# Expert weights of a PEER layer brought in by pairs of blocks instead of one by one

## The chip, the cores and the metric

One NeuronCore of one Trainium2 chip. The metric is the device time of one execution in microseconds (us), as the median over the runs; lower is better. The kernel is written straight against the engines: PE (matrix multiply), DVE (vector), ACT (scalar/activation), POOL and SP, each with its own instruction stream, ordered among themselves only by semaphores.

## The reference, cut to what matters

One encoder layer is applied to 768 tokens (512 of a prompt, 256 of a sample): RMSNorm, one input projection, differential attention beside a bidirectional mLSTM, an output projection, then the PEER layer, a gated per-layer embedding, and a last RMSNorm. The change lies in PEER, which has 16,384 experts of one neuron each:

```python
idx = (e1 * N_KEYS + e2)            # 8 heads x 16 experts per token
def block(args):
    xb, ib, gb = args
    a = einsum('td,tkd->tk', xb, u[ib])
    act = gelu(a) * gb
    return einsum('tk,tkd->td', act, v[ib])
```

`u` and `v` are (16384, 1024) in float32.

## The kernel before

The 768 tokens are six tiles of 128. For the four prompt tiles (512 tokens) PEER is computed densely: all 16,384 experts, in 128 blocks of 128, against all 512 tokens ("up"), the result through GELU and out to memory, later multiplied by a gate matrix that is zero where an expert was not chosen, and taken through `v` ("down"). For the two sample tiles the chosen rows are gathered one by one: 256 gathers of 512 KB from `u`, each with one dot product on DVE (L1632), and 256 from `v`, each with one multiply-add (L1647).

The up phase runs n from 0 to 127. Each engine has its own loop over n; the streams meet only in semaphores.

- **SP** loads block n of `uT` (512 KB, float32, 128 x 1024) into `uf[n % 4]`, L550, after the split of block n - 4.
- **ACT** turns it into bfloat16, `uh[n % 4]` (`cast_u`, L1208), after the matmuls of block n - 4 (`up_done`). In its loop, pass n is: cast block n + 3, GELU of block n (L1275) and its store to `scr_gelu`, evacuation of a finished gate unit (L1286), and the ACT share of the search.
- **DVE** takes the difference, `ul = uf - uh`, also in bfloat16 (`split_u`, L1542), after that cast. Its pass n is: split block n + 2; the "tables" of a token tile if it is due (L1622 to L1625); one-hot matrices of a gate unit if due (`build`, L1706 to L1710); then the planned background: search steps of the top-k (L1564 to L1604) and dot products for gathered rows.
- **PE**, `up(n)` (L950), waits for split n and for GELU n - 2 (the PSUM bank), and issues 24 bf16 matmuls of 128x512: `uh*xh`, `uh*xl`, `ul*xh` for eight chunks. After it come the 16 small matmuls of a gate unit whose slot is below n (L962).

A gate unit covers 8 tokens. The slots of the 16 units of token tile t start at n = 14 + 28t and lie at offsets 0, 1, 3, 5, 7, 8, 10, 12, 14, 15, 17, 19, 21, 22, 24 and 26. At n = 14 + 28t PE first transposes the tile's tables (`turn_tables`, L970), and DVE waits for that before it copies them (L1622). The search for tile t + 1 is spread over the 28 passes of tile t; its first 14 passes (n = 0 to 13) hold the search of tile 0. What the plan puts in a pass is fixed by `plan_up` and does not change.

The gathers run on POOL (L646) through a ring of row buffers; a gather waits until the dot product has released its place. After the up phase SP loads blocks of `v` (2 MB, L555): `load_v(0)` early, `load_v(1)` only after `u_split` has reached 128, since its buffer lies over `uf`.

`uh` and `ul` of a block lie next to each other, 512 words each, block after block, so that four blocks fill 4096 words without a gap.

Of the kernel before, what the change touches and what calls it, by code (L numbers as in the profile page):

```python
# [21 lines left out]
ALU = mybir.AluOpType  # L22
ACT = mybir.ActivationFunctionType
# [7 lines left out]
DC = D // P  # L31
# [11 lines left out]
NK = 128  # L43
# [30 lines left out]
def norms_before(k, event):  # L74
    earlier = NORMS[:NORMS.index(k)]
    tiles = sum(NORM_TILES[e] for e in earlier)
    return {"ssq": tiles, "var": tiles, "rstd": tiles, "hn": tiles, "trans": 2 * tiles, "hT": 2 * tiles}[event]
# [78 lines left out]
def unit_slot(u):  # L156
    t, j = divmod(u, P // TU)
    return FIRST + TILE_SLOTS * t + TILE_SLOTS * j // (P // TU)
# [38 lines left out]
def hymba_layer(nc, x_a, x_b, pT_a, pT_b, norm_mix, w_in, gate_w, gate_b, conv_w, lambda_qk, attn_gain,  # L197
# [3 lines left out]
    with ctx:  # L201
# [3 lines left out]
        def sem(name):  # L205
            return ctx.enter_context(nc.semaphore(name))
# [4 lines left out]
        def view(at, *dims):  # L211
            n = 1
            for d in dims:
                n *= d
            assert at + n <= WORDS, (at, dims)
            v = arena[:, at:at + n]
            if len(dims) == 2:
                return v.rearrange("p (a b) -> p a b", a=dims[0])
            if len(dims) == 3:
                return v.rearrange("p (a b c) -> p a b c", a=dims[0], b=dims[1])  # L220
            return v

        def halves(at, n, *dims):

            v = arena[:, at:at + n].bitcast(BF16)
            if len(dims) == 2:
                return v.rearrange("p (a b) -> p a b", a=dims[0])
            if len(dims) == 3:
                return v.rearrange("p (a b c) -> p a b c", a=dims[0], b=dims[1])
            return v  # L230
# [65 lines left out]
        uf = view(MT_AT, 4, DC * NK)  # L296
        UB_AT = VM_AT
        uh = [halves(UB_AT + i * 1024, 512, DC, NK) for i in range(4)]
        ul = [halves(UB_AT + i * 1024 + 512, 512, DC, NK) for i in range(4)]
        assert UB_AT + 4096 <= AV_AT  # L300
        oh = arena[:, HT_AT:HT_AT + 4096].bitcast(BF16).rearrange(
            "p (s a t n u) -> p s a t n u", s=2, a=4, t=TU // 2, u=2)
# [137 lines left out]
        u_ready = [sem(f"u_ready{i}") for i in range(4)]  # L440
        uh_done, u_split, up_done, gelu_done = sem("uh_done"), sem("u_split"), sem("up_done"), sem("gelu_done")
# [61 lines left out]
        def _(sp):  # L503
# [40 lines left out]
                for n in range(first + NIN + 2, first + PER_SEQ):  # L544
                    load_block(n)

            for n in range(NK):
                if n >= 4:
                    sp.wait_ge(u_split, n - 3)
                sp.dma_start(uf[:, n % 4], uT[n]).then_inc(u_ready[n % 4], 16)  # L550

            def load_v(g):
                if g >= 2:
# [464 lines left out]
        def _(act):  # L1018
            a = nc.scalar

            def norm(k, tiles, scratch, loaded=0, ready=None):
                def root(i):
                    act.wait_ge(N["var"], norms_before(k, "var") + i + 1)
                    c = slice(tiles[i], tiles[i] + 1)
                    a.activation(rstd[:, c], var[:, c], ACT.Sqrt).then_inc(N["rstd"], 1)

                for i, t in enumerate(tiles):
                    if loaded:
                        act.wait_ge(x_ready[t], loaded)
                    if ready:  # L1030
                        act.wait_ge(ready[0], ready[1] + i * ready[2])
                    if i >= 1:
                        act.wait_ge(N["ssq"], norms_before(k, "ssq") + i)
                    a.activation(scratch, X[:, t], ACT.Square, accum_out=ssq[:, t:t + 1]).then_inc(N["ssq"], 1)
                    if i >= 1:
                        root(i - 1)
                root(len(tiles) - 1)
# [134 lines left out]
            def queries(s):  # L1172
                q, t0, nt = Q[s], FIRST_TILE[s], TILES[s]
                k = "ffn" + s

                def take_scores(h):
                    act.wait_ge(q["ps_done"], h + 1)
                    if h >= 2:
                        act.wait_ge(score_out[s][h % 2], 16 * (h // 2))
                    a.activation(sst[s][:, h % 2], ps[:, 6 + h % 2, 0:nt * P].rearrange("p (t n) -> p t n", t=nt),  # L1180
                                 ACT.Copy).then_inc(q["ps_copied"], 1)

                norm(k, range(t0, t0 + nt), junk, ready=(q["out_added"], nt + 1, 1))
                norm_copies(k, nt, hT[s])
                for h in range(2 * PH):
                    act.wait_ge(q["pq_done"], h + 1)
                    if h >= 2:
                        act.wait_ge(q["ps_done"], h - 1)
                    elif h == 0:
                        act.wait_ge(subk_ready, 16 * (1 + ORDER.index(s)))  # L1190
                    a.activation(qT[s][:, h % 2], ps[:, 2 + h % 2, 0:nt * P], ACT.Copy).then_inc(q["pq_copied"], 1)
                    if h >= 1:
                        take_scores(h - 1)
                    if h == 1 and s == "A":
                        act.wait_ge(N["hT"], norms_before(k, "hT") + 2 * nt)
                        a.activation(xh, hT[s], ACT.Copy).then_inc(x_split, 1)
                    if h == 2 * PH - 2 and s == "A":
                        for n in range(2):
                            cast_u(n)
                take_scores(2 * PH - 1)  # L1200

            def cast_u(n):
                act.wait_ge(u_ready[n % 4], 16 * (n // 4 + 1))
                if n < 2:
                    act.wait_ge(row_used, WIDE)
                if n >= 4:
                    act.wait_ge(up_done, n - 3)
                a.activation(uh[n % 4], uf[:, n % 4].rearrange("p (c n) -> p c n", c=DC), ACT.Copy).then_inc(uh_done, 1)  # L1208

            def load_scores(i):  # L1210
                if i == 0 or i == 2:
# [59 lines left out]
            def gelu(n):  # L1271
                if n >= 2:
                    act.wait_ge(ga_out[n % 2], 16 * (n // 2))
                act.wait_ge(up_done, n + 1)
                a.activation(gst_a[:, n % 2], ps[:, n % 2, :], ACT.Gelu).then_inc(gelu_done, 1)  # L1275
                act.wait_ge(gelu_done, n + 1)
                act.dma_start(scr_a[n], gst_a[:, n % 2]).then_inc(ga_out[n % 2], 16)
# [14 lines left out]

            act.wait_ge(x_split, 2)
            load_scores(2)
            cast_u(2)
            units = 0
            for n in range(NK):
                if n + 3 < NK:
                    cast_u(n + 3)
                gelu(n)  # L1300
                while units < UNITS and unit_slot(units) < n:
                    evacuate(units)
                    units += 1
                background(UP_PLAN[n])
# [37 lines left out]
        def _(dve):  # L1342
            v = nc.vector
# [192 lines left out]
                        variance("ffn" + s, range(t0, t0 + nt), g - nt - 1)  # L1536
                    fill("out", g)

            def split_u(n):
                dve.wait_ge(uh_done, n + 1)  # L1540
                x = uf[:, n % 4].rearrange("p (c n) -> p c n", c=DC)
                v.tensor_tensor(ul[n % 4], x, uh[n % 4], ALU.subtract).then_inc(u_split, 1)  # L1542

            def queries(s, fill):
                q, t0, nt = Q[s], FIRST_TILE[s], TILES[s]
                k = "ffn" + s
                tiles = range(t0, t0 + nt)
                for i in range(2):
                    scaled(k, tiles, i, wbc, 2 + ORDER.index(s), norm_out[k]) if i < nt - 1 else None
                variance(k, tiles, nt - 1)  # L1550
                for i in range(min(2, nt - 1), nt):
                    scaled(k, tiles, i, wbc, 2 + ORDER.index(s), norm_out[k])
                for h in range(2 * PH):
                    if h == 2 and s == "A":
                        dve.wait_ge(x_split, 1)
                        v.tensor_tensor(xl, hT[s], xh, ALU.subtract).then_inc(x_split, 1)
                    fill("wq", h)
                if s == "A":
                    for n in range(2):
                        split_u(n)  # L1560


            def top16(vals, inds, x):
# [147 lines left out]

            units = 0
            for n in range(NK):
                if n + 2 < NK:
                    split_u(n + 2)
                tables = [step for step in UP_PLAN[n] if step[0] == "tables"]
                background(tables)
                while units < UNITS and unit_slot(units) <= n:
                    build(units)
                    units += 1  # L1720
                background([step for step in UP_PLAN[n] if step[0] != "tables"])
# [32 lines left out]
            for o in range(2 * ND):  # L1754
                t, half = divmod(o, 2)
                x = X[:, t, half * 512:half * 512 + 512]
# [5 lines left out]
            for g in range(2 * NT):  # L1762
# [5 lines left out]
                x = X[:, t, 512 * i:512 * i + 512]  # L1768
# [49 lines left out]
```

## Time and profile before

| what | us |
|---|---|
| median of 3 runs | 2637.7 |
| lowest, highest | 2620.75, 2647.01 |
| the profiled execution, device time | 2638.31 |
| its span in the trace | 2636.6 |
| up phase in the trace | 858 to 1642 |
| down phase in the trace | 1642 to 2487 |

Times in the rows below count from the start of the span. What a row says of one execution is that of the profiled one, which lies 0.6 us from the median.

### The profile page before, as it was taken

What the parts mean: (1) busy time and instruction counts of PE and PEld (TensorE: products, weight loads), DVE (VectorE), ACT (ScalarE), POOL (GpSimd) and SP (SyncE); (2) the same over time, 40 slices, a digit from 0 to 9 for tenths busy, and PEclk for the clock granted to TensorE, in tenths of its full rate; (3) what the DMA queues carried; (4) which work ended last, traced back from release to release, by engine and by line L of the source; (5) the groups of instructions that cost most, each with busy time, mean ns of one, the idle gap of its engine ahead of it and who ended that gap; (6) DMA issues with size and microseconds to landing.
All of it is one profiled execution on the core that took longest, in us unless ns stands there. A gap on an engine that the chain in (4) does not pass through costs nothing.

```text
span 2636.6 us, 27146 instructions
## 1 busy us (share of the span) xinstructions
PE 2319.6 (88%) x9992; PEld 1138.0 (43%) x9992; DVE 1853.5 (70%) x3509; ACT 786.5 (30%) x1218; POOL 773.7 (29%) x616
## 2 busy tenths in 40 slices
PE   6989998887899889999998999688888889798796
PEld 4446643445355335454454454233333333333342
DVE  2350197778646789999999987677677777777512
ACT  3241112117022234444444544222222222222211
POOL 0000101211656013223232444344344444444100
PEclk9989998988999989999999999899989999999898
DMA  4323313223879548687777999998989999899401
GB/s 159 128 77 119 132 65 111 74 83 122 292 248 365 185 145 309 235 316 279 279 275 266 333 365 369 360 349 305 339 298 349 319 331 325 323 332 326 147 8 48
DMA packets 238932, 625.40 MB, mean 237 GB/s; under 512 B 17616, under 2 KB 83536, under 8 KB 231632
## 3 DMA queue, kind: packets, MB, share of 16 engines
q1 hardware_dynamic: 141424, 275.49, 29.9%
q0 software_dynamic: 75776, 274.76, 29.2%
q10 hardware_dynamic: 21600, 73.41, 7.1%
q8 instruction: 80, 1.31, 0.2%
q14 instruction: 52, 0.43, 0.0%
HBM read 547.05 MB, written 76.55 MB: 237 GB/s over the span
## 4 chain that ended last, share of the span: by engine, by line
DVE 34%; PE 32%; DMA 26%; issue 3%; ACT 2%; POOL 2%; SPq 1%; DVEq 0%; ACTq 0%
PE ps L709 20%; DMA arena<-scr_gates 16%; DVE arena L1632 5%; DVE arena L1542 4%; DMA arena<-peer_v,pk 4%; DMA arena<-peer_u,pk 4%; DVE arena L1647 3%; PE ps L810 3%; DVE arena L1739 3%; DVE arena L1710 2%; PE ps L995 2%; PE ps L950 2%; DVE pk L1568 2%; DVE pk L1565 2%; POOL arena L646 2%
## 5 line engine op out<-in xcount | busy, mean ns | idle before, releaser
L995 PE MATMUL ps<-arena 128*128 128x512 bf16 x3072 | 709.7, 395 | 134.9 <-DVE arena L1734 134.9
L950 PE MATMUL ps<-arena 128*128 128x512 bf16 x3072 | 688.9, 384 | 24.0 <-DVE arena L1542 17.6
L646 POOL DMA_INDIRECT arena<-peer_u,pk x256 | 361.3, 1411 | 692.0 <-DVE pk L1632 627.2
L709 PE MATMUL ps<-arena 128*128 128x512 f32 (+2 forms) x1552 | 551.3, 513 | 6.2 <-ACT arena L1168 2.5
L995 PEld LDWEIGHTS ps<-arena 128*128 128x128 bf16 x3072 | 308.0, 101 | 536.6 <-DVE arena L1739 121.8
L646 POOL DMA_INDIRECT arena<-peer_v,pk x256 | 362.2, 1415 | 478.2 <-DVE arena L1647 446.1
L950 PEld LDWEIGHTS ps<-arena 128*128 128x128 bf16 x3072 | 300.2, 99 | 384.2 <-DVE arena L1542 23.8
L709 PEld LDWEIGHTS ps<-arena 128*128 128x128 f32 x1552 | 285.7, 193 | 253.2 <-issue 237.0
L1647 DVE SCALAR_TENSOR_TENSOR arena<-arena,pk 128x1024 f32<-128x1024 f32 x256 | 328.2, 1282 | 77.3 <-DMA arena<-peer_v,pk 67.9
L1632 DVE CUSTOM_DVE_ANT_0 arena<-arena 128x1024 f32<-128x1024 f32 x256 | 308.1, 1219 | 90.6 <-DMA arena<-peer_u,pk 89.4
L1313 ACT ACTIVATE arena<-arena 128x1024 bf16<-128x1024 f32 x128 | 134.3, 1051 | 544.5 <-DMA arena<-peer_v 441.5
L1729 DVE TENSOR_TENSOR arena<-arena 128x512 f32<-128x512 f32 x128 | 87.7, 686 | 119.5 <-DMA arena<-scr_gates 119.5
L1275 ACT ACTIVATE arena<-ps 128x512 f32<-128x512 f32 x128 | 76.4, 597 | 315.8 <-PE ps L950 296.7
L1542 DVE TENSOR_TENSOR arena<-arena 128x1024 bf16<-128x1024 f32 x128 | 156.0, 1220 | 18.3 <-ACT arena L1208 18.1
L1739 DVE TENSOR_TENSOR arena<-arena 128x1024 bf16<-128x1024 f32 x128 | 155.8, 1218 | 8.4 <-ACT arena L1313 8.4
L1208 ACT ACTIVATE arena<-arena 128x1024 bf16<-128x1024 f32 x128 | 135.5, 1060 | 55.3 <-ACT arena L1275 25.9
L1286 ACT ACTIVATE arena<-ps 128x512 f32<-128x512 f32 x128 | 126.0, 1089 | 50.2 <-PE ps L962 48.1
L629 POOL TENSOR_SCALAR_AFFINE_SELECT arena<-arena 128x128 f32<-128x128 f32 x48 | 20.8, 453 | 353.3 <-ACT arena L1090 352.9
L810 PE MATMUL ps<-arena 128*128 128x512 f32 x216 | 109.9, 632 | 14.9 <-ACT small L1076 14.9
L1318 ACT ACTIVATE arena<-arena 128x512 bf16<-128x512 f32 x128 | 79.3, 620 | 77.9 <-DVE arena L1729 77.5
L1734 DVE TENSOR_TENSOR arena<-arena 128x512 bf16<-128x512 f32 x128 | 87.5, 684 | 10.3 <-ACT arena L1318 10.3
L962 PE MATMUL ps<-arena 128*128 128x128 bf16 x1024 | 71.7, 222 | 20.7 <-DVE arena L1710 20.7
(170 smaller groups left out, 1675.4 us busy)
## 6 DMA issues: line engine op xcount, KB each, us to landing
arena<-uT SPq DMA_DIRECT2D x128, 512.0 KB, 5.5
arena<-peer_v SPq DMA_DIRECT2D x32, 2048.0 KB, 19.4
scr_gelu<-arena ACTq DMA_DIRECT2D x128, 256.0 KB, 5.0
scr_gates<-arena ACTq DMA_DIRECT2D x16, 2048.0 KB, 11.5
arena<-scr_gelu SPq DMA_DIRECT2D x32, 1024.0 KB, 9.7
arena<-scr_gates SPq DMA_DIRECT2D x32, 1024.0 KB, 17.2
arena<-w_in SPq DMA_DIRECT2D x14, 2048.0 KB, 8.1
arena<-peer_wq SPq DMA_DIRECT2D x8, 2048.0 KB, 10.9
```

Source lines behind the costliest of these rows:

```text
L646: g.indirect_dma_start(out=u_rows[place], out_offset=None, in_=peer_u if r < NS * NSLOT else peer_v, in_offset=bass.IndirectOffsetOnAxis(a ...
L709: mm = nc.tensor.matmul(out, lhs(c), rhs(c), start=(c == 0), stop=(c == n - 1))
L810: nc.tensor.matmul(ps[:, 6 + grp % 2, :], hT[s][:, c, t * P:(t + 1) * P], W[:, n % 2, c, :], start=(c == 0), stop=False)
L950: mm = nc.tensor.matmul(ps[:, n % 2, :], w[n % 4][:, c, :], x[:, c, :], start=(c == 0 and w is uh and x is xh), stop=(c == DC - 1 and w is ...
L995: mm = nc.tensor.matmul(ps[:, 2 * t + half, :], abf[b][:, pa, k, t * P:(t + 1) * P], vbf[b][:, pv, k, half * 512:half * 512 + 512], start= ...
L1208: a.activation(uh[n % 4], uf[:, n % 4].rearrange("p (c n) -> p c n", c=DC), ACT.Copy).then_inc(uh_done, 1)
L1286: ins = a.activation(gst[p % 2][:, :, at:at + 4].rearrange("p k t -> p t k"), ps[:, 2 + 2 * (u % 2) + b, :].rearrange("p (t k) -> p t k", ...
L1313: a.activation(vbf[b][:, 0, k], vf[b][:, k], ACT.Copy).then_inc(vh_done, 1)
L1542: v.tensor_tensor(ul[n % 4], x, uh[n % 4], ALU.subtract).then_inc(u_split, 1)
L1632: v.tensor_tensor_reduce(x, x, xn[:, i], 1.0, 0.0, ALU.mult, ALU.add, dots[:, i, k:k + 1]).then_inc(row_used, 1)
L1647: v.scalar_tensor_tensor(x, u_rows[place], coef[:, i, k:k + 1], x, ALU.mult, ALU.add).then_inc(row_used, 1)
L1739: v.tensor_tensor(vbf[b][:, 1, k], vf[b][:, k], vbf[b][:, 0, k], ALU.subtract).then_inc(vl_done, 1)
```

## The change

Two blocks are handled at a time. The same memory for four blocks is now used as two pairs; one 1 MB load, one cast of 128 x 2048 and one subtraction of 128 x 2048 stand where there were two of each at half the size. SP waits for the split of the pair two before; ACT casts pair q (blocks 2q and 2q + 1) once `up` of block 2q - 3 is done; in ACT's loop the cast moves behind the GELU and is issued in odd passes only; DVE splits pair n/2 + 1 in even passes only. PE is not touched: `up(n)` still waits for `u_split` to reach n + 1, which now moves in steps of two.

```diff
+        u_halves = halves(UB_AT, 4096, 4, 2, DC * NK)
...
-            for n in range(NK):
-                if n >= 4:
-                    sp.wait_ge(u_split, n - 3)
-                sp.dma_start(uf[:, n % 4], uT[n]).then_inc(u_ready[n % 4], 16)
+            for q in range(NK // 2):
+                if q >= 2:
+                    sp.wait_ge(u_split, 2 * (q - 1))
+                k = 2 * (q % 2)
+                sp.dma_start(uf[:, k:k + 2], uT[2 * q:2 * q + 2].rearrange("k p n -> p k n")).then_inc(u_ready[q % 2], 16)
...
-                        for n in range(2):
-                            cast_u(n)
+                        cast_u(0)
...
-            def cast_u(n):
-                act.wait_ge(u_ready[n % 4], 16 * (n // 4 + 1))
-                if n < 2:
+            def cast_u(q):
+                act.wait_ge(u_ready[q % 2], 16 * (q // 2 + 1))
+                if q < 1:
                     act.wait_ge(row_used, WIDE)
-                if n >= 4:
-                    act.wait_ge(up_done, n - 3)
-                a.activation(uh[n % 4], uf[:, n % 4].rearrange("p (c n) -> p c n", c=DC), ACT.Copy).then_inc(uh_done, 1)
+                if q >= 2:
+                    act.wait_ge(up_done, 2 * (q - 1))
+                k = 2 * (q % 2)
+                a.activation(u_halves[:, k:k + 2, 0], uf[:, k:k + 2], ACT.Copy).then_inc(uh_done, 2)
...
-            cast_u(2)
+            cast_u(1)
             units = 0
             for n in range(NK):
-                if n + 3 < NK:
-                    cast_u(n + 3)
                 gelu(n)
+                if n % 2 == 1 and n + 3 < NK:
+                    cast_u((n + 3) // 2)
...
-            def split_u(n):
-                dve.wait_ge(uh_done, n + 1)
-                x = uf[:, n % 4].rearrange("p (c n) -> p c n", c=DC)
-                v.tensor_tensor(ul[n % 4], x, uh[n % 4], ALU.subtract).then_inc(u_split, 1)
+            def split_u(q):
+                dve.wait_ge(uh_done, 2 * q + 2)
+                k = 2 * (q % 2)
+                v.tensor_tensor(u_halves[:, k:k + 2, 1], uf[:, k:k + 2], u_halves[:, k:k + 2, 0], ALU.subtract).then_inc(u_split, 2)
...
-                    for n in range(2):
-                        split_u(n)
+                    split_u(0)
...
             for n in range(NK):
-                if n + 2 < NK:
-                    split_u(n + 2)
+                if n % 2 == 0 and n + 2 < NK:
+                    split_u(n // 2 + 1)
```

## Rows read from the trace of the kernel before

**Rows 1.** The page, parts 1 and 2: busy time by engine, and DVE by slices.

```profile
PE 2319.6 (88%) x9992; PEld 1138.0 (43%) x9992; DVE 1853.5 (70%) x3509; ACT 786.5 (30%) x1218; POOL 773.7 (29%) x616
...
DVE  2350197778646789999999987677677777777512
```

**Rows 2.** Stretches: us, then busy us of PE, PEld, DVE, ACT, POOL; PE clock, DMA share, GB/s.

```profile
858.00:948.00 90.00, 69.10 (x290) 28.62 (x291) 73.18 (x219) 23.16 (x28) 4.49 (x4) 0.94 0.48 154
...
1119.00:1290.00 171.00, 163.90 (x937) 81.90 (x935) 167.46 (x371) 78.49 (x92) 50.49 (x32) 0.98 0.80 284
...
1460.00:1642.00 182.00, 181.74 (x1050) 91.01 (x1048) 147.14 (x225) 82.29 (x97) 87.13 (x59) 1.00 0.97 364
```

**Rows 3.** Groups by line, 1119 to 1290: xcount, busy us, mean ns, idle before.

```profile
L1542 DVE TENSOR_TENSOR arena<-arena 128x1024 bf16<-128x1024 f32 x29 | 35.4, 1221 | 0.0
...
L1208 ACT ACTIVATE arena<-arena 128x1024 bf16<-128x1024 f32 x28 | 29.7, 1062 | 8.0 <-ACT arena L1275 5.0 <-ACT arena L1286 1.8 <-DVE pk L1568 1.2
...
L962 PE MATMUL ps<-arena 128*128 128x128 bf16 x260 | 18.5, 224 | 7.1 <-DVE arena L1710 7.1
...
L1599 DVE TENSOR_TENSOR arena<-pk 128x2048 f32<-128x2048 f32 x2 | 4.6, 2293 | 0.1
```

**Rows 4.** The chain of waits, 1085 to 1145: start us, us, what.

```profile
1104.90 2.21 DVE arena L1603
...
1114.53 1.14 DVE arena L1542
...
1116.87 1.22 DVE arena L1710 x2
...
1119.22 10.36 PE ps L950 x48
...
1130.87 0.29 DVE pk L1622
```

**Rows 5.** The timeline, 1124 to 1130: GELU, cast, split at a tile's entry.

```profile
1124.50 0.60 ACT L1275 ACTIVATE arena<-ps 128x512 f32<-128x512 f32 x1 [2.38 <-PE ps L950]
...
1125.55 1.06 ACT L1208 ACTIVATE arena<-arena 128x1024 bf16<-128x1024 f32 x1 [0.46 <-ACT arena L1275]
...
1129.27 1.23 DVE L1542 TENSOR_TENSOR arena<-arena 128x1024 bf16<-128x1024 f32 x1
...
1129.68 0.60 ACT L1275 ACTIVATE arena<-ps 128x512 f32<-128x512 f32 x1 [3.07 <-PE ps L950]
```

**Rows 6.** The timeline of the head, 867 to 962.

```profile
867.86 2.00 ACT L1208 ACTIVATE arena<-arena 128x1024 bf16<-128x1024 f32 x2 [12.32 <-DMA scr_scores<-arena]
...
872.52 0.30 DVE L1564 MAX8 pk<-arena 128x8 f32<-128x128 f32 x1 [2.35 <-DMA arena<-scr_scores]
...
944.39 1.04 ACT L1208 ACTIVATE arena<-arena 128x1024 bf16<-128x1024 f32 x1
...
947.48 13.22 PE L950 MATMUL ps<-arena 128*128 128x512 bf16 x48 [4.35 <-ACT arena L1275]
...
960.80 0.60 ACT L1275 ACTIVATE arena<-ps 128x512 f32<-128x512 f32 x1 [3.07 <-PE ps L950]
...
961.07 0.29 DVE L1622 CAST pk<-ps 128x128 bf16<-128x128 f32 x1 [2.01 <-PE ps L970]
```

**Rows 7.** The page, part 6: the loads of the blocks, KB each, us to landing.

```profile
arena<-uT SPq DMA_DIRECT2D x128, 512.0 KB, 5.5
```

**Rows 8.** The chain of waits in the last tile and after it.

```profile
1478.98 11.05 DMA arena<-peer_u,pk
...
1614.67 11.59 DMA arena<-peer_u,pk
...
1634.27 13.14 DMA scr_gates<-arena
```

**Rows 9.** The timeline after block 125: the last split, and the first cast of `load_v(1)`.

```profile
1633.27 1.22 DVE L1542 TENSOR_TENSOR arena<-arena 128x1024 bf16<-128x1024 f32 x1
...
1649.27 1.06 ACT L1313 ACTIVATE arena<-arena 128x1024 bf16<-128x1024 f32 x1 [1.63 <-DMA arena<-peer_v]
```

## The prediction

> **What bounds the kernel now.** I began with the page. PE is busy 88% of the span and DVE only 70%, which points at PE; but the slices show DVE at nine tenths through several slices in a row in the middle, the first part of the up phase, where the change is [rows 1]. So I asked for the stretches. Between 1119 and 1290, one token tile of 28 blocks, DVE is busy 167.5 of 171 us and PE 163.9; the tiles before and after it look the same. In the last tile, 1460 to 1642, DVE has only 147 of 182 us, PE 181.7, and the DMA engines are 97% busy; in the head, 858 to 948, neither is full [rows 2]. The groups by line then say who yields to whom in the full tile: PE's gate matmuls wait 7.1 us in all for DVE's one-hot matrices, while the splits wait 0.0 us for their casts [rows 3].
>
> The chain of waits gives the cycle of such a tile. It runs through DVE alone, from the tables (L1622) through builds, splits, dots and search to the build of offset 24, which ends at 1118.1. Then it crosses to PE: gate unit, two blocks of 10.36 us together, gate unit, transposed tables, and back to DVE's tables at 1130.87 [rows 4]. The reader should see two things: DVE's own work is the bound of a tile, and its spare time at the crossing is tiny, for the split that stands right before the tables starts at 1129.27, 1.6 us before them [rows 5].
>
> **What the change removes.** 64 of 128 splits, casts and loads, each of the other 64 twice as large. A split is 1.22 us in itself [rows 3] but holds the next DVE instruction up for 1.14 [rows 4]. A subtraction of 128x2048 isn't in the trace. The nearest rows are float32 operations of two tensors at that size: 2.29 us in itself [rows 3], 2.21 to the next instruction [rows 4]. Nothing gained would be 2 x 1.14 = 2.28. I take 2.21, and keep 2.28 as the upper end; below it I see no room, as the float32 operand that sets the pace of 1.22 for 1024 stays. So a pair saves 0.07 us of DVE. The cast of a pair lies between 1.95 and 2 x 1.06 = 2.12 us; two in a row took 2.00 [rows 6], and I take 1.99, since only a start-up between them can go.
>
> Here the Trainium skill would count more. Its page "VectorE: DVE Perf Modes", in the section on the TRN2 errata, gives a float32 operation of two tensors (N + 151)/0.96 ns and says that one large tile pays the fixed part once. That would be 157 ns a pair, and the sum below would be about 4 us lower. The durations of the trace agree with it (1.22 and 2.29 us), but the steps from one instruction to the next do not: half of the fixed part is already hidden.
>
> **Loads.** One 512 KB load lands 5.5 us after its issue [rows 7]. A pair's load is issued once the pair two before is split, some four blocks (over 20 us) before its cast; even twice 5.5 us fits. I cost it at nothing; if the cover were gone, a pair would wait up to 5.5 us, to be seen as ACT waiting for `uT`. SP has nothing else queued behind these loads but the loads of `v`.
>
> **What it moves: DVE's lead.** This is the main term. Before, the cast of block m needed `up(m-4)`. Now the even block of a pair needs `up(2q-3)`, one block later, and its cast comes behind that block's GELU and is two blocks long. From the GELU's start to a cast's start are 1.05 us [rows 5]; with the cast (1.99) and the hand-over to DVE (0.03) a pair's split can't start before 3.07 us after the start of GELU 2q-3. DVE then needs 2.21 until the next instruction.
>
> At a tile's entry DVE has light passes and had built up a lead. At n = 42 it started split 44 at 1129.27, even before GELU 41 at 1129.68 [rows 5]. Now it must wait: 1129.68 + 3.07 + 2.21 = 1134.96 for the tables behind it, in place of 1130.87 [rows 4], which is +4.1 us. Behind the waiting split stand the tables, a build and the whole search. Since DVE's own work is the bound of the tile, none of this is caught up: PE uses up its slack and then waits for the builds that much longer. Within a tile the other even passes come later than 3.07 us after that GELU once DVE has lost 3 to 4 us, so it is one wait a tile, not fourteen. Against it stand 24 splits of 1.14 that become 12 of 2.21 between the tables and the last build on the chain: 27.4 - 26.5, -0.8 us. Net +3.3 a tile, for the entries at n = 42, 70 and 98: **+9.9 us**.
>
> **The head.** Pair 1 is split behind two casts in a row (from 867.86, 2.00 us), so until 872.1, just before the scores come in at 872.52 [rows 6]; hidden. From there DVE's search is the chain until its result at 944: nine splits (10.3 us) become four pairs (8.8), -1.4. Then ACT cast block 13 for 1.04 us before GELU 10, which released PE at 947.48; in the new order that cast isn't in front: -1.1. So `up(12)` starts 2.5 us earlier, and GELU 13, at 960.80, comes at 958.3. DVE's tables of n = 14, at 961.07 before, now stand behind pair 8: 958.3 + 3.07 + 2.21 = 963.6 [rows 6]. Together **+2.5 us** at that point. For block 0 PE waits 1.0 us longer, which is hidden as the chain there runs through the scores.
>
> **The last tile and the end.** DVE isn't full here; the chain runs in a ring: dot, gather on POOL, some 11 us of DMA, next dot (eight such DMA pieces between 1479 and 1626, of which the first and the last are shown) [rows 8]. A DVE that is 4 us late issues its first gather 4 us late, and the ring keeps it; PE followed it with almost no slack at the end. So I take 0 further, with -4.1 (all of it caught up) as the other end. After the last build comes one certain gain: the last split was at 1633.27, and `load_v(1)` behind it landed at 1649.27 [rows 9], beside the 13.14 us store of the last gates that is on the chain [rows 8]. The last pair is split before the build, so `load_v(1)` starts some 4.8 us earlier and leaves the store more of the DMA: between 0 and -4.8, and I take **-2**.
>
> **Sum.** +9.9 + 2.5 - 2 = +10.4 on 2638.3, so **2648.7 us**. The profiled execution is 0.6 us above the median, so nothing is moved for that. Own range, with the bounds: the last tile caught up and the store gaining all, +3.5; the pair at 2.28 and no gain at the end, +15: 2642 to 2654.
>
> **Rivals.**
> (a) Faster: the lead was spare. If a DVE that starts a tile 4 us later still has its builds ready when PE wants them, only the savings stay: 3 x -0.8, -2.5 in the head, -2 at the end: -6.9, 2631.4 us. For it: PE is busy 96% of a full tile too [rows 2], so that there it is nearly as much the bound as DVE, and it can wait for DVE only where DVE is behind. Against it: PE already waits 7.1 us a tile for builds, and DVE has no idle time to give. It decides if DVE's idle time per full tile grows by over 4 us while the tile doesn't get longer. The Trainium skill sides with it: "Perfetto Trace Analysis", section on optimizing Scalar/DVE operations, says that grouping helps where the engine is saturated, as DVE is here at 98%. The same section wants instructions broken up where an engine that is not saturated makes others wait.
> (b) Much slower: bursts. In the last tile the DMA is 97% busy. If each of the eight ring pieces meets 512 KB more in front of it, at the stretch's 364 GB/s that is 1.44 us each, 11.5 in all, over the forecast: 2660. For it: the ring is bound by latency. Against it: the bytes are the same, so that each burst has a gap behind it.
> (c) No change: the lead is lost, but the ring takes the whole delay back, and the savings make up the rest; about 2638. For it: DVE has 35 us free in the last tile. Against it: the ring, not DVE, sets the pace there.
>
> **Chances.** Forecast 0.52, (a) 0.18, (b) 0.13, (c) 0.17. All but (b) lie within 1% (26 us, about what a measurement of this kernel can tell from no change), and (b) lies near it. The three runs of before spread over 26 us, so a median can stray some us either way. Within 1%: 0.80; slower by more: 0.13, mostly (b) with a stray upwards; faster by more: 0.07, (a) with a stray or something unseen. The range reaches to (a) and to (b): 2630 to 2662.
>
> **What would show it.** Right: L1542 with 64 instructions of 2.29 us, waiting for ACT L1208 some 4 to 5 us once at each of n = 42, 70 and 98, and at n = 14; full tiles about 3 us longer, 174 for 171; PE's waits for L1710 and for splits up by the same in each; the casts following GELUs of odd blocks. Wrong: full tiles of 170 us or less; a split that waits in most even passes (then the step of one wait a tile fails); ACT waiting for `uT`; ring DMA pieces clearly longer in the last tile.

## The result, and the profile after

The changed kernel takes 2647.1 us (median of 13 runs, 2641.7 to 2652.5), the kernel before 2631.1 in the same comparison: 1.0065 times as long, 95% interval 1.0046 to 1.0083. It is 16 us slower (12 to 22 by that interval); the forecast was 10.4.

The forecast of 2648.7 us lies only 1.6 us from the 2647.1 measured, and that nearness is luck: it started from 2638.3, and the kernel before has a median of 2631.1 over 13 runs. A start 7.2 us too high and a difference 5.6 us too small nearly cancel.

Busy time by group on the page of the kernel before, splits and gate matmuls:

```profile
L1542 DVE TENSOR_TENSOR arena<-arena 128x1024 bf16<-128x1024 f32 x128 | 156.0, 1220 | 18.3 <-ACT arena L1208 18.1
...
L962 PE MATMUL ps<-arena 128*128 128x128 bf16 x1024 | 71.7, 222 | 20.7 <-DVE arena L1710 20.7
```

The same, with the casts and the loads, on the page of the changed kernel:

```profile
L1544 DVE TENSOR_TENSOR arena<-arena 128x2048 bf16<-128x2048 f32 x64 | 146.3, 2287 | 39.7 <-ACT arena L1210 39.6
...
L1210 ACT ACTIVATE arena<-arena 128x2048 bf16<-128x2048 f32 x64 | 122.3, 1910 | 42.8 <-ACT arena L1277 29.7
...
L964 PE MATMUL ps<-arena 128*128 128x128 bf16 x1024 | 72.5, 224 | 36.5 <-DVE arena L1711 36.5
...
arena<-uT SPq DMA_DIRECT2D x64, 1024.0 KB, 7.9
```

Line numbers have moved by one or two. The pair's split is 2.29 us and its cast 1.91. DVE's idle time in front of the splits is 39.7 us where it was 18.3. Within a tile there was none before [rows 3]; now 4.77 us stand at each of the three entries n = 42, 70 and 98, and the other 25 us lie in the head, up to n = 14. PE's wait for the one-hot matrices is 36.5 us over the whole up phase, 15.8 more than before.

The chain of waits at a tile's entry (n = 70), where [rows 4] show the same crossing one tile earlier:

```profile
1293.98 1.22 DVE arena L1711 x2
...
1295.24 1.09 PE ps L964 x16
1296.33 10.37 PE ps L952 x48
...
1306.79 0.61 ACT arena L1277
...
1307.86 1.92 ACT arena L1210
...
1309.91 2.29 DVE arena L1544
```

Before, the chain went from PE's tables straight back to DVE. Now ACT and a split lie between them: GELU, cast, split, and only then the tables. The timeline has the wait itself, and the tables behind it; [rows 5] show the split that came before its GELU:

```profile
1309.91 2.29 DVE L1544 TENSOR_TENSOR arena<-arena 128x2048 bf16<-128x2048 f32 x1 [4.77 <-ACT arena L1210]
...
1312.11 0.28 DVE L1623 CAST pk<-ps 128x128 bf16<-128x128 f32 x1
```

DVE stands still for 4.77 us, with tables, build and search behind it. The waits of the following tile, 1312 to 1486:

```profile
PE ps L964 <- DVE arena L1711: 10.9, 6, 5.3
DVE arena L1544 <- ACT arena L1210: 9.5, 2, 4.8
```

Two waits in that stretch, the ones at its two ends, and none in the passes between. PE waits 10.9 us for the builds where it waited 7.1 [rows 3]: the delay has been passed on. Over the step from one tile's tables to the next DVE is busy 166.0 of 173.9 us, before 167.1 of 170.6: it works 1 us less and stands idle 7.9 us in place of 3.5.

To see where the time went I cut each trace at the same places: first search instruction, tables (DVE's first copy) of n = 14, 42, 70 and 98, issue of the last gate store, first matmul of the down phase. Each line is one profiled execution, in us; the ratio comes from the timed runs.

| kernel | search to tables 14 | 14 to 42 | 42 to 70 | 70 to 98 | 98 to last store | store to down | ratio to before |
|---|---|---|---|---|---|---|---|
| before | 88.5 | 169.8 | 170.6 | 170.6 | 162.2 | 27.8 | 1 |
| before, again | 87.2 | 169.8 | 170.6 | 170.6 | 161.8 | 29.6 | |
| changed | 91.3 | 173.1 | 173.9 | 174.0 | 164.7 | 26.9 | 1.0065 |
| changed, again | 91.4 | 173.1 | 173.9 | 174.0 | 166.4 | 27.0 | |
| e1 loads only | 87.2 | 169.8 | 170.6 | 170.6 | 163.2 | 27.8 | 1.0027 |
| e2 late, single | 89.7 | 172.0 | 172.8 | 172.8 | 163.9 | 28.8 | 1.0023 |
| e3 cast first | 90.1 | 172.1 | 172.9 | 172.9 | 166.6 | 27.3 | 1.0056 |
| e4 third buffer, early | 86.1 | 169.1 | 169.8 | 169.8 | 167.0 | 24.8 | 1.0001 |
| e5 third buffer, late | 90.4 | 173.1 | 173.9 | 174.0 | 166.9 | 26.2 | 1.0057 |
| e7 e4, single loads | 85.5 | 169.0 | 169.8 | 169.8 | 161.9 | 26.1 | 0.9997 |
| e8 pairs, single loads | 91.0 | 173.2 | 174.0 | 174.0 | 163.9 | 25.0 | 1.0054 |
| e6 one block later | 101.5 | 205.5 | 208.0 | 208.4 | 178.0 | 25.8 | 1.0551 |

The ratios rest on 12 or 13 timed runs of each version, 7 of e8 and 4 of e6, and on 11 to 35 of the kernel before beside them.

Between the two kernels, as means of the two profiles each: +3.5 to the tables of n = 14, +10.0 in the three tiles, +3.5 in the last, -1.8 at the end, +15.2 in all. The spans of the first profiles differ by 4.4 us only, since the down phase of the profiled execution before happened to be 11 us longer. From the first matmul of the down phase to the end of the span these traces have between 957 and 978 us, and kernels alike in everything differ there by 4 and by 13 us.

### The profile page after: what moved, and what is told of

Its sections match the earlier page's. It is cut to its first block, busy times and chain, and to the rows that moved or that the text cites. A ratio compares the mean times of both kernels' runs of the same rounds, so it can differ in the third digit from the quotient of the medians.

```text
span 2641.0 us, 26951 instructions
## 1 busy us (share of the span) xinstructions
PE 2313.1 (88%) x9992; PEld 1136.2 (43%) x9992; DVE 1849.7 (70%) x3445; ACT 780.4 (30%) x1154; POOL 784.4 (30%) x616
## 3 DMA queue, kind: packets, MB, share of 16 engines
q0 software_dynamic: 75776, 274.76, 29.4%
q1 hardware_dynamic: 140400, 275.49, 29.4%
## 4 chain that ended last, share of the span: by engine, by line
DVE 34%; PE 32%; DMA 26%; issue 4%; ACT 3%; POOL 1%; SPq 1%; ACTq 0%; DVEq 0%
PE ps L711 21%; DMA arena<-scr_gates 13%; DMA arena<-peer_v,pk 6%; DMA arena<-peer_u,pk 4%; DVE arena L1633 4%; DVE arena L1648 4%; DVE arena L1544 4%; DVE arena L1740 3%; PE ps L812 3%; DVE arena L1711 2%; PE ps L952 2%; DVE pk L1566 2%; DVE pk L1569 2%; DVE pk L1568 1%; DVE arena L1735 1%
## 5 line engine op out<-in xcount | busy, mean ns | idle before, releaser
L648 POOL DMA_INDIRECT arena<-peer_u,pk x256 | 383.7, 1499 | 686.7 <-DVE pk L1633 619.0
L648 POOL DMA_INDIRECT arena<-peer_v,pk x256 | 350.6, 1370 | 478.5 <-DVE arena L1648 444.9
L1315 ACT ACTIVATE arena<-arena 128x1024 bf16<-128x1024 f32 x128 | 134.1, 1051 | 530.1 <-DMA arena<-peer_v 429.1
L1544 DVE TENSOR_TENSOR arena<-arena 128x2048 bf16<-128x2048 f32 x64 | 146.3, 2287 | 39.7 <-ACT arena L1210 39.6
L1740 DVE TENSOR_TENSOR arena<-arena 128x1024 bf16<-128x1024 f32 x128 | 155.8, 1218 | 3.9 <-ACT arena L1315 3.9
L1210 ACT ACTIVATE arena<-arena 128x2048 bf16<-128x2048 f32 x64 | 122.3, 1910 | 42.8 <-ACT arena L1277 29.7
L964 PE MATMUL ps<-arena 128*128 128x128 bf16 x1024 | 72.5, 224 | 36.5 <-DVE arena L1711 36.5
```

Source lines behind the costliest of these rows:

```text
L648: g.indirect_dma_start(out=u_rows[place], out_offset=None, in_=peer_u if r < NS * NSLOT else peer_v, in_offset=bass.IndirectOffsetOnAxis(a ...
L1210: a.activation(u_halves[:, k:k + 2, 0], uf[:, k:k + 2], ACT.Copy).then_inc(uh_done, 2)
L1315: a.activation(vbf[b][:, 0, k], vf[b][:, k], ACT.Copy).then_inc(vh_done, 1)
L1544: v.tensor_tensor(u_halves[:, k:k + 2, 1], uf[:, k:k + 2], u_halves[:, k:k + 2, 0], ALU.subtract).then_inc(u_split, 2)
L1740: v.tensor_tensor(vbf[b][:, 1, k], vf[b][:, k], vbf[b][:, 0, k], ALU.subtract).then_inc(vl_done, 1)
```

## The experiments

**The same kernels again.** Two more profiles, to learn what repeats.

> The kernel before, unchanged, for a second profile. Lead theory: the step from one tile's tables to the next is set by DVE alone and repeats to 0.1 us (170.6); the landing of the first scores (872.5 in the first profile), the last tile (162.2 us from its tables to the store of the last gates) and the down phase hang on DMA and differ by some us from run to run. Rival (the 1 to 4 us by which those stretches were longer in the runs with paired loads are real): they repeat as well as the tiles do.

> The changed kernel, unchanged, for a second profile. Lead theory: 173.9 us a full tile again, the tables of n = 14 18.7 us after the start of up(12); last tile 164.7 and score landing 873.8 differ by some us. Rival: both repeat within 0.5 us.

The single executions took 2643.0 and 2655.1 us. The tiles repeat to 0.1 us. The head scatters by over a microsecond (the two matmul blocks from `up(12)` took 13.22 us in one profile of the kernel before, at a mean granted clock of 0.79, and 11.87 in the other, at 0.88; in the changed kernel 13.25 and 13.41, at 0.79 and 0.78), the first scores landed at 872.5 and 873.3, and 873.8 and 871.3, and the last tile differs by up to 1.7. Over all profiles here the search starts between 871.3 and 879.0 us, latest in e1 and in the three kernels with a third buffer (875.9 to 879.0); whether the edits move it stays open. So tiles can be read from one profile, the other stretches only roughly.

**e2: the lead alone.** On the kernel before, only ACT's order is changed:

```diff
             cast_u(2)
+            cast_u(3)
             units = 0
             for n in range(NK):
-                if n + 3 < NK:
-                    cast_u(n + 3)
                 gelu(n)
+                if n % 2 == 1 and n + 3 < NK:
+                    cast_u(n + 3)
+                    cast_u(n + 4)
```

> Nothing is paired. Single casts of blocks 2q and 2q + 1 are issued back to back behind GELU 2q - 3, as in the changed kernel; loads and splits as before. Lead theory: at a tile's entry DVE waits for both casts' first block, 1.05 + 1.0 + 0.03 us behind the GELU, then 1.14: tables of n = 42 at 1129.7 + 2.1 + 1.1, +2.1 us an entry, no saving in a tile; tables of n = 98 +8 us, whole kernel +7 to +11 us. Rival (the size of the instructions and loads is what costs): 0.

The tables of n = 70 and 98 in its timeline:

```profile
1309.15 0.28 DVE L1624 CAST pk<-ps 128x128 bf16<-128x128 f32 x1
...
1481.95 0.28 DVE L1624 CAST pk<-ps 128x128 bf16<-128x128 f32 x1
```

172.8 us, +2.2 a tile for +2.1 expected, with nothing paired. The first matmul of the down phase is 12.6 us later than in the first profile of the kernel before, of which 2.2 lie ahead of the search. The timed ratio is 1.0023 (1.0003 to 1.0044), +6 us, just under the 7 to 11 that were expected; its interval covers both. Casting late costs time in a tile by itself.

**e3: 1 us of the wait taken back.** The changed kernel, cast in front of the GELU:

```diff
-                gelu(n)
                 if n % 2 == 1 and n + 3 < NK:
                     cast_u((n + 3) // 2)
+                gelu(n)
```

> The changed kernel with the pair's cast in front of the GELU of the odd block, not behind it. Lead theory: the cast starts with the end of the matmuls instead of 1.05 us after the start of the GELU, so each of the four entries gives 1 us back: tables of n = 98 some 4 us earlier than in the changed kernel (+10 against before), whole kernel 4 us faster than the changed one, +12 against before. Rival (PE waits for the later GELU): no faster than the changed kernel, and L952 waits for L1277 in many blocks.

Tiles of 172.9 against 173.9: 1.0 us an entry, as expected. In the whole it is 1.0056 (1.0036 to 1.0075), which can't be told from the changed kernel; the tables of n = 98 came 4 to 6 us earlier, the last tile was 1 us longer.

**e4, e5: lead and instruction size pulled apart.** A third pair buffer for the bfloat16 halves lets the cast of pair q wait for the matmuls of pair q - 3 in place of q - 2. e5 has the buffer with the late cast, e4 also moves the cast one block up. `load_v(0)` waits for block 119, as the buffer lies where it writes.

```diff
-        u_halves = halves(UB_AT, 4096, 4, 2, DC * NK)
+        u_halves = [halves(at, 2048, 2, 2, DC * NK) for at in (UB_AT, UB_AT + 2048, AV_AT)]
...
+        def pair_place(q):
+            return q % 3 if q < 60 else q % 2
...
-                if q >= 2:
-                    act.wait_ge(up_done, 2 * (q - 1))
+                if earlier_user(q) >= 0:
+                    act.wait_ge(up_done, 2 * earlier_user(q) + 2)
...
                 gelu(n)
-                if n % 2 == 1 and n + 3 < NK:
-                    cast_u((n + 3) // 2)
+                if n % 2 == 0 and n + 4 < NK:
+                    cast_u((n + 4) // 2)
```

> The changed kernel with a third pair buffer for the bfloat16 halves and the pair's cast one block earlier, behind GELU 2q - 4; loads, casts and splits stay paired. Lead theory: the split at an entry no longer waits for its cast, full tiles fall to 169.8 us, tables of n = 98 about 5 us earlier than in the kernel before, whole kernel -5 us (0.998). Rival (pairing itself costs: long instructions, bursts): stays at +8 us or more.

> The changed kernel with the third pair buffer, but with the cast at its late place behind GELU 2q - 3. Lead theory: the buffer alone gives nothing, since the place in ACT's order holds the cast back: 173.9 us a full tile, whole kernel as the changed one, +14 to +18 us. Rival (the buffer is what the casts wait for, and the last tile and end gain from it): near e4_three_early, 0 to +3 us.

e4's tables of n = 70 and 98:

```profile
1301.36 0.29 DVE L1634 CAST pk<-ps 128x128 bf16<-128x128 f32 x1 [0.17 <-PE ps L982]
...
1471.20 0.29 DVE L1634 CAST pk<-ps 128x128 bf16<-128x128 f32 x1 [0.46 <-PE ps L982]
```

The tables wait for PE again, as before [rows 6], and the tile takes 169.8 us, just the 0.8 less that was expected from the savings. With the late cast the same three buffers give 173.9 (e5, 1.0057, 1.0037 to 1.0076, +15 us as expected). So the place in ACT's order makes the whole 4.1 us, and the long instructions cost nothing in a tile; they save a little. The -5 us for the kernel did not come: 1.0001 (0.9978 to 1.0024). Against the means of before, the stretches up to the tables of n = 98 gave 4.1 us, the last tile took 5.0, and the way from the last store to the down phase gave 3.9. From search to down phase that is -3.0; the search itself started some 3.5 us later in this profile.

**e1, e7, e8: the size of the loads.** Loads by pairs on the kernel before (e1), and loads of 512 KB under e4 (e7) and under the changed kernel (e8). The edit of e7 and e8; that of e1 goes the other way, as in the change itself:

```diff
-            for q in range(NK // 2):
-                if q >= 2:
-                    sp.wait_ge(u_split, 2 * (q - 1))
...
+            for n in range(NK):
+                if n >= 4 and n % 2 == 0:
+                    sp.wait_ge(u_split, n - 2)
+                sp.dma_start(uf[:, n % 4], uT[n]).then_inc(u_ready[n % 4], 16)
```

> Only the loads go by pairs (1 MB); casts and splits stay single and at their old places. Lead theory: the loads have over 20 us of cover, so nothing moves: within 3 us of the kernel before, full tiles still 170.6 us. Burst rival (bigger loads hold up the gathers of the last tile): +3 to +12 us, all of it between the tables of n = 98 and the store of the last gates.

> As e4_three_early (third buffer, early cast, paired casts and splits), but the loads are single again, 512 KB each. Burst theory: the last tile falls from 167.0 us in e4_three_early to about 162 to 164, and the kernel to -3 to -6 us against before. Rival (load size is without effect, the last tile only scatters or loses by the early casts): as e4_three_early, within 2 us of before.

> The changed kernel (two pair buffers, paired casts and splits, late cast), but with single 512 KB loads. Lead theory with bursts as a second, small term: full tiles 173.9 us again, last tile about 162 to 164 us in place of 164.7 and 166.4, whole kernel +11 to +14 us against before. If bursts are nothing: last tile 164.7 to 167 us. If the loads were the main cost: full tiles back to 170.6 us and the kernel near before.

In e7 and e8 the two loads of a pair stand behind one wait and go out right behind each other. e8's timeline:

```profile
1350.32 0.80 SPq L551 DMA_DIRECT2D arena<-uT  x2
```

So they halve the size of a transfer, but 1 MB is still asked for at once. Whether the burst costs time they can't tell; only e1 against the kernel before differs in that, and there the loads also start later.

The waits of the last tile (1470 to 1640), first in e4, then in e7:

```profile
DVE arena L1644 <- DMA arena<-peer_u,pk: 36.9, 18, 6.4
```

```profile
DVE arena L1644 <- DMA arena<-peer_u,pk: 28.3, 18, 4.7
```

The loads don't change the length of the full tiles in any of the three. In e1, whose single casts stand early, the cover of over 20 us that was expected isn't there: a load waits for the second split of the pair two before. ACT waits for `uT` 19.3 us in the head, 7.4, 12.8 and 6.3 in the three full tiles, without these getting longer, and 14.0 in the last. Its waits from 1480 to 1640:

```profile
ACT arena L1209 <- DMA arena<-uT: 14.0, 6, 4.4
```

DVE's waits for gathered rows are 36.9 us in e4 and 28.3 in e7, but one of e4's, 6.4 us long, ends at 1639.9, behind that tile's last gate store at 1638.2. Up to the last stores they are 30.4 and 28.3, while e7's tile is 5.1 us shorter, so these waits don't account for it. Under the changed kernel 512 KB loads give 163.9 for 164.7 and 166.4, and e1 is at 163.2 for 162.2 and 161.8. The sign is the same three times, the size is 1 to 5 us and hangs on single profiles, and those of the changed kernel differ by 1.7. The gathers themselves land no later: from issue to landing they take 8.3 and 8.2 us (median in the last tile) in the kernel before, 7.8 and 8.5 in the changed one, 8.0 in e1, 8.7 in e4, 8.3 in e7 and 8.1 in e8.

The timed ratios are 1.0027 (1.0006 to 1.0048) for e1, 0.9997 (0.9979 to 1.0016) for e7 and 1.0054 (1.0031 to 1.0076) for e8. e7 can't be told from e4, nor e8 from the changed kernel, so the time shows no cost of the larger transfer. e1 is 7 us slower than before, outside the 3 us of its lead theory, yet in its profile the way from search to down phase is as long as before (789.3 and 789.6 us): where the 7 us lie stays open. e7 is the fastest of the paired kernels, but not measurably faster than the kernel before.

What does go with the length of the last tile is PE's wait for the one-hot matrices. From 1475 to 1640, first before, then changed:

```profile
PE ps L962 <- DVE arena L1710: 0.3, 1, 0.3
```

```profile
PE ps L964 <- DVE arena L1711: 5.0, 3, 2.5
```

PE was busy 181.7 of 182 us there [rows 2], so it has nothing to make such a wait up from. Counted from the tables to the last store, with the length of that tile in brackets, PE waits for these matrices 0.3 and 0 us in the two profiles of before (162.2, 161.8) and 0 in e7 (161.9), 1.3 in e1 (163.2), 2.8 in e2 and 3.3 in e8 (both 163.9), 5.0 and 5.5 in the changed kernel (164.7, 166.4), 4.8 in e3 (166.6) and 7.0 in e5 (166.9). In e4 it is 3.4 us, less than the 5.0 by which the tile is longer (167.0). So the waits and the lengths go together, though not to the microsecond.

**e6: the lead cut once more.**

```diff
-                if n % 2 == 1 and n + 3 < NK:
-                    cast_u((n + 3) // 2)
+                if n % 2 == 0 and 2 <= n and n + 2 < NK:
+                    cast_u((n + 2) // 2)
```

> The changed kernel with the pair's cast one block later still, behind GELU 2q - 2. Lead theory: the split at an entry waits for one more block (6.4 us from GELU 41 to GELU 42), and the even passes at the end of a tile begin to wait too: full tiles of 180 to 187 us in place of 173.9, whole kernel +20 to +40 us over the changed one. Rival (the wait at an entry is a symptom, PE or DMA sets the time): the tiles stay near 174 us.

1.0551 (1.0516 to 1.0586), +145 us and 208 us a tile: far more than the 180 to 187 us expected. Its waits in a full tile, 1181 to 1388:

```profile
DVE arena L1544 <- ACT arena L1210: 37.9, 11, 11.9
...
PE ps L964 <- DVE arena L1711: 29.4, 10, 5.3
```

Eleven waits a tile in place of one, and PE waits 29.4 us for the builds where it waited 10.9. The timeline has one of the waits:

```profile
1205.17 1.91 ACT L1210 ACTIVATE arena<-arena 128x2048 bf16<-128x2048 f32 x1 [0.48 <-ACT arena L1277]
...
1207.18 2.29 DVE L1544 TENSOR_TENSOR arena<-arena 128x2048 bf16<-128x2048 f32 x1 [1.15 <-ACT arena L1210]
```

My reading: GELU (its end), cast, split and build now have to fit into the one block that PE still has in hand. Where they don't, PE waits for the build, its next block ends later, and with it the next cast. With one block more in hand the same wait came once a tile. A second part comes from TensorE's clock. From one tile's tables to the next the mean granted clock is 0.92 here and 0.99 in the changed kernel, and PE is busy 176.6 us in place of 162.5. Of the 34 us that such a tile is longer, 14 are PE's longer busy time and 20 its idle time; the expectation had no term for the first.

## Why the prediction was right, and where it was off

- **What bounds a tile**: right. With single, early casts a full tile took 170.6 us in all three profiles (before twice, e1), and the delay of an entry went through to the next.
- **The lead, +4.1 an entry and -0.8 of savings**: right. 3.3 a tile was forecast and 3.3 to 3.4 measured, three times; +9.9 forecast for the three, +10.0 measured. e2 shows the cause without pairing, e4 the saving without the late cast, e3 and e6 move the wait in both directions. Cast and hand-over made 3.12 us from the GELU where 3.07 was worked out: the cast was shorter (1.91 for 1.99, and under the 1.95 that was taken as its lower end), the way from ACT to DVE longer (0.13 for 0.03).
- **One wait a tile**: right for the changed kernel.
- **The head, +2.5**: +2.7 against the profile it was worked out from, +3.5 as a mean of two each. Up to `up(12)` the search stretch was 2.4 us shorter (2.5 forecast), and the tables came 18.7 and 18.8 us after it (18.6 worked out). The rest is the second profile of before, whose two blocks ran 1.35 us faster at the higher granted clock. DVE's wait at n = 14 was 10.0 us, not the 4 to 5 named as a sign.
- **Loads at nothing**: right for their own wait, since ACT never waits for `uT` in the changed kernel. The cover was smaller than the "over 20 us": between 1100 and 1640 a pair's load was issued 16 us before its cast as a median, 13 at the least, and took up to 14 us to land. That it was enough was closer than the text has it.
- **The last tile, "I take 0 further"**: this is the step that failed. It measured +2.5 and +4.6. The ring kept the delay, as the text said, but the stretch also became longer. Of the 4.8 us between the forecast of 10.4 and the 15.2 of the traces, 3.5 lie here. "PE followed it with almost no slack" is what was left unpriced: PE, full in that tile, waits 5.0 and 5.5 us for the one-hot matrices where it waited 0.3 and 0. e2 and e8, both with 512 KB loads and the late cast, have 163.9, some 2 us more than the 162.0 before, so part of it goes with the late cast. Why the ring delivers those builds late was not tried.
- **Rival (b)**, bursts: its 11.5 us did not come, and its sign, gathers clearly longer in the last tile, isn't there (8.3 and 8.2 us before, 7.8 and 8.5 changed). Whether the paired loads cost 1 to 5 us of the last tile stays open.
- **The end, -2**: -1.8 measured, no more than the two profiles of before differ by (27.8 and 29.6). `load_v(1)` was indeed issued 7.7 us before the last gate store in both profiles of the changed kernel, and within 0.6 us of it before. All kernels with paired splits have 24.8 to 27.3 us there, all without 27.8 to 29.6. That the earlier load is the cause was only argued.
- **Rival (a)**, that the lead was spare, fell: DVE's idle time rose by 4.4 us a tile and the tile got 3.3 longer. The Trainium skill's rule in "Perfetto Trace Analysis", section on optimizing Scalar/DVE operations, that grouping helps a saturated engine holds for the instruction alone (e4: -0.8 us a tile), where hardly anything is made to wait. By an estimate from the fixed part that the Trainium skill gives in "VectorE: DVE Perf Modes", section on the TRN2 errata, it would have been 1.9 a tile; the trace's 0.07 us a pair was the right size.
- **Rival (c)** fell too: the ring gave nothing back.
- **Its range**: 2638.3 + 15 is 2653, not 2654. The difference of 10.4 lies under the measured interval of 12 to 22 us.

## What to carry to other kernels

Joining two steps of a pipeline in the same memory halves the number of instructions and also takes away one step of lead; find the instruction that waits longest after the join, list what stands behind it on its engine, and ask whether that engine has idle time in that stretch. An engine that is never seen waiting may be living off that lead. Where it has none to spare, look for a buffer or a place in the producer's order first, and join afterwards.

## What the runs showed of the hardware

Steps between DVE instructions are shorter than their durations: two subtractions of 1.22 us lie 1.14 apart, so that joining them saved 0.07 us and not 0.15. For ACT the join saved more, 1.91 us against 2.00 for two in a row [rows 6]. With the DMA engines 97% busy, the 512 KB gathers of another queue landed no later beside 1 MB loads (7.8 and 8.5 us) than beside 512 KB ones (8.3 and 8.2), though a rival had put 1.44 us on each. In e6, where PE stands idle for 31 us of a full tile in place of 11, its mean granted clock there is 0.92 in place of 0.99, and the same matmuls take 176.6 us for 162.5.
